# Inverse norms of layer 1 taken from the finished rows of layer 0, by way of DRAM

**Profile.** One profiled execution on the slowest core, in us unless ns is written; L12 is line 12 of the kernel. 1 busy time (PEld: TensorE's weight loads), 2 busy tenths in 40 slices (PEclk: granted clock), 3 DMA queues, 4 the chain that ended last, 5 costly groups with the idle time before them and its releaser, 6 DMA issues.

```text
span 938.1 us, 16029 instructions; the slowest of 8 cores (934.6 to 938.1 us)
## 1 busy us (share of the span) xinstructions
PE 916.6 (98%) x4575; PEld 435.8 (46%) x4666; DVE 589.0 (63%) x993; ACT 426.0 (45%) x1103; POOL 425.2 (45%) x376
## 2 busy tenths in 40 slices
PE   6989999999999999999999999999999999999997
PEld 4544444444444444444444444444444444444443
DVE  3566687968868786886845455463545644555435
ACT  4263554463463535445264354544535355353312
POOL 5332435543543444435546463543535535355342
PEclk9999999999999999999999999999999999999999
DMA  9998343656575144425969534243243333331142
GB/s 186 170 212 236 113 125 120 116 121 172 88 197 141 71 135 108 162 68 116 223 157 195 143 111 135 70 133 113 100 127 116 111 89 120 106 135 46 56 147 112
DMA packets 59622, 122.03 MB, mean 130 GB/s; under 512 B 7680, under 2 KB 36608, under 8 KB 59536
## 3 DMA queue, kind: packets, MB, share of 16 engines
q1 hardware_dynamic: 54208, 104.09, 37.8%
q0 software_dynamic: 5328, 16.91, 11.7%
HBM read 104.33 MB, written 33.56 MB: 147 GB/s over the span
## 4 chain that ended last, share of the span: by engine, by line
PE 85%; DMA 4%; issue 3%; DVE 3%; ACT 2%; POOL 1%; DVEq 0%; SPq 0%; POOLq 0%; ACTq 0%
PE psG L455 51%; PE psO L591 20%; PE psG L556 11%; DMA ring<-x 2%; DMA Win<-win 2%; PE psG L569 1%; PE psG L591 1%; DVE tmpw L802 1%; ACT xs L627 1%; DVE hT L736 1%; POOL small L961 0%; ACT tmpo L702 0%; PE psG L533 0%; ACT xs L619 0%; ACT xs L635 0%
## 5 line engine op out<-in xcount | busy, mean ns | idle before, releaser
L455 PE MATMUL psG<-hT,Win 128*128 128x512 bf16 (+1 forms) x2531 | 566.5, 377 | 4.0 <-issue 0.4
L455 PEld LDWEIGHTS psG<-hT,Win 128*128 128x128 bf16 x2592 | 251.1, 98 | 285.1 <-issue 6.2
L997 POOL TENSOR_TENSOR ring<-ring,tmpo 128x1024 f32<-128x1024 f32 x60 | 147.5, 2458 | 85.6 <-DVE tmpo L927 85.5
L702 ACT ACTIVATE tmpo<-psO 128x1024 f32<-128x1024 f32 x60 | 61.2, 1020 | 123.6 <-PE psO L591 123.6
L591 PE MATMUL psO<-Wout,yT 128*128 128x512 bf16 x506 | 115.4, 379 | 0.3
L556 PE MATMUL psG<-Wv,hT 128*128 128x512 bf16 x504 | 112.5, 379 | 0.4
L991 POOL TENSOR_TENSOR small<-small 128x1 f32<-128x1 f32 x64 | 41.6, 650 | 155.8 <-DVE small L903 152.9
L627 ACT ACTIVATE xs<-ring,small 128x256 bf16<-128x256 f32 x224 | 93.5, 498 | 26.3 <-POOL small L961 26.3
L591 PE MATMUL psO<-Win,yT 128*128 128x512 bf16 x450 | 103.8, 379 | 0.7
L675 ACT ACTIVATE vbuf<-psG,small 128x512 bf16<-128x512 f32 x64 | 46.3, 773 | 118.9 <-DVE small L840 118.9
L986 POOL TENSOR_TENSOR yT<-tmpa,tmps 128x512 bf16<-128x512 f32 x64 | 80.6, 1270 | 32.9 <-DVE tmps L846 32.5
(11 more groups left out here) (86 smaller groups left out, 774.2 us busy)
## 6 DMA issues: line engine op xcount, KB each, us to landing
ring<-x SPq DMA_DIRECT2D x72, 512.0 KB, 5.9
ring<-x SPq DMA_DIRECT2D x224, 128.0 KB, 4.1
x<-ring SPq DMA_DIRECT2D x32, 512.0 KB, 3.5
out<-ring SPq DMA_DIRECT2D x31, 512.0 KB, 2.8
Win<-win POOLq DMA_DIRECT2D x8, 512.0 KB, 14.1
Win<-winz POOLq DMA_DIRECT2D x8, 512.0 KB, 13.1
Wout<-wout POOLq DMA_DIRECT2D x4, 512.0 KB, 25.0
Wv<-winv POOLq DMA_DIRECT2D x4, 512.0 KB, 14.6
```

Of the source, the lines that this page charges most:

```text
L455: i = e.matmul(out=dst, lhsT=Win[:, slot, dk, :], rhs=rhs[:, dk, :], start=(dk == 0), stop=(dk == 7))
L702: e.activation(out=tmpo[nOut[s] % 2][:, :], in_=pso(k, j), func=AF.Square, scale=RD, accum_out=c_pss(k, j)).then_inc(a_po, 1)
L997: e.tensor_tensor(out=x_in[:, :], in0=x_in[:, :], in1=tmpo[n % 2][:, :], op=ALU.add).then_inc(g_add, 1)
```

**Old kernel.**

- time, median of 3 runs: 937.9 us (937.64 to 938.8)
- the profiled execution's own time: 939.62 us
- its span on the slowest core (core 0): 938.1 us
- spans of the 8 cores: 934.6 to 938.1 us
- busy: PE, DVE, ACT, POOL: 916.6, 589.0, 426.0, 425.2 us
- DMA: 122.03 MB
- granted TensorE clock: 0.996 to 0.998 of full speed

**Computes.**

```python
def rmsnorm(x, g):
    y = xf * lax.rsqrt(jnp.mean(xf * xf, axis=-1, keepdims=True) + EPS)
    return (y * g.astype(jnp.float32)).astype(x.dtype)

def reference(...):
    for i in range(DEPTH):                      # DEPTH = 2
        h = rmsnorm(x, pre_norm[i])
        m = even_layer(h, ...) if i % 2 == 0 else odd_layer(h, ...)
        x = x + rmsnorm(m, post_norm[i])
    return x
```

**Modification.** Each of layer 0's finished rows is squared whole by ACT (`sqn`) with one sum for each position, one output projection after the row's addition: (p, 0) after out(p, 1), (p, 1) after out(p, 2), (p, 2) after out(p, 3), and (p, 3) after the first `out` of the next tile (`end`). The squares themselves go to buffers that are idle then: `vbuf`, which only layer 1 uses, and for the last five rows `xpbuf`. POOL makes the four inverse norms of a tile (`rn`), SP stores them to DRAM (`rst`, 128 x 4), and eight tiles later loads them in four DMAs in the layout that `pre` reads (`rld`, at the start of iteration n - 1). For tiles 8 to 15 `sq`, `ssum` and `var` fall away. `pre` waits for the row and for the norms instead, and itself for the `xs` buffer. A residual row's buffer in the ring now goes back only after its square too.

```diff
         def nxt(*kinds):
-            return [] if last else [(kind, n, i) for kind, i in kinds]
+            return [] if last else [(kind, n, i) for kind, i in kinds
+                                    if n < NT or kind not in ("sq", "ssum", "var")]
+
+        def own(u, q=p):
+            return [("sqn", q, u)] if 0 <= q < NT else []
...
-        head = []
+        head, end, done = [], [], []
         if k >= 2:
             head += [("st", k - 2, 3)]
+            if k - 2 < NT:
+                end = own(3, k - 2)
+                done = [("rn", k - 2, 0), ("rst", k - 2, 0)]
+        if NT <= n < NB:
+            head += [("rld", n, 0)]
         head += nxt(("ldp", 2), ("ldp", 3))
...
-            st += [("B", k, 0)] + prv(("out", 0)) + nxt(("ssum", 0), ("var", 0)) + prv(("pvar", 0)) + [("conv", k, 0)]
+            st += [("B", k, 0)] + prv(("out", 0)) + end + nxt(("ssum", 0), ("var", 0)) + prv(("pvar", 0)) + [("conv", k, 0)]
...
-            st += prv(("out", 1), ("pvar", 1)) + nxt(("sq", 2)) + prv(("pst", 1)) + mid2
+            st += prv(("out", 1), ("pvar", 1)) + own(0) + done[0:1] + nxt(("sq", 2)) + prv(("pst", 1)) + mid2 + done[1:]
...
-            st += prv(("out", 2), ("pvar", 2)) + [("conv", k, 2)] + [("rsum", 2, 0)] * (k == 2) + [("cterm", 3, 0)] * (k == 3)
+            st += prv(("out", 2), ("pvar", 2)) + own(1) + [("conv", k, 2)] + [("rsum", 2, 0)] * (k == 2) + [("cterm", 3, 0)] * (k == 3)
...
-            st += prv(("out", 3), ("pvar", 3)) + [("conv", k, 3)] + prv(("pst", 3)) + [("B", k, 3)]
+            st += prv(("out", 3), ("pvar", 3)) + own(2) + [("conv", k, 3)] + prv(("pst", 3)) + [("B", k, 3)]
...
+        sq_to = lambda k, u: vbuf[:, u, :] if (k, u) < (NT - 2, 3) else xpbuf[u][:, 0:512].bitcast(BF16)
...
-        nXs = nSq
+        nXs = nPre
...
                 else:
                     e.wait_ge(*stored["st", k, u])
+                    if k < NT:
+                        e.wait_ge(a_sqn, nSqn["sqn", k, u])
...
+                if kind == "rst":
+                    e.wait_ge(g_rn, nRn["rn", k, 0])
+                    e.dma_start(out=rn_d[k, :, :], in_=c_nr(k)).then_inc(s_rst[par(k)], 16)
+                if kind == "rld":
+                    e.wait_ge(s_rst[par(k)], 16 * ((k - NT) // 2 + 1))
+                    if k >= NT + 2:
+                        e.wait_ge(a_xs, nPre["pre", k - 2, 3])
+                    for a in range(4):
+                        e.dma_start(out=c_r(k, 0, 16)[32 * a:32 * a + 32, :].rearrange("j (g u) -> j g u", g=4),
+                                    in_=rn_d[k - NT, :, :].rearrange("(g j) u -> j g u", j=32)
+                                    ).then_inc(s_rld[par(k)], 16)
...
+                elif kind == "sqn":
+
+                    e.wait_ge(g_add, nOut["out", k, j])
+                    if nSqn[s] > 4:
+                        e.wait_ge(a_sqn, nSqn[s] - 4)
+                    if k >= 2:
+                        e.wait_ge(g_rn, nRn["rn", k - 2, 0])
+                    if (k, j) >= (NT - 2, 3):
+                        e.wait_ge(d_xh, len(realB))
+                    e.activation(out=sq_to(k, j), in_=row("ldr", k, j)[:, :], func=AF.Square, scale=RD,
+                                 accum_out=c_nss(k, j)).then_inc(a_sqn, 1)
...
-                    e.wait_ge(g_r, nVar[var_of(k, j)])
+                    if k < NT:
+                        e.wait_ge(g_r, nVar[var_of(k, j)])
+                    else:
+                        e.wait_ge(*loaded("ldp", k, j))
+                        e.wait_ge(s_rld[par(k)], 64 * ((k - NT) // 2 + 1))
+                        q = next(q for q in nXs if nXs[q] == nXs[s] - 4)
+                        e.wait_ge(d_tr, nTr["tr", q[1], q[2]] - 4 * NPE - 1)
...
+                elif kind == "rn":
+                    nss = small[:, 354 + par(k) * 8:358 + par(k) * 8]
+                    e.wait_ge(a_sqn, nSqn["sqn", k, 3])
+                    e.tensor_scalar(out=nss, in0=nss, scalar1=EPS, scalar2=0.0, op0=ALU.add,
+                                    op1=ALU.add).then_inc(g_neps, 1)
+                    e.wait_ge(g_neps, nRn[s])
+                    if k >= 2:
+                        e.wait_ge(s_rst[par(k)], 16 * (k // 2))
+                    e.tensor_tensor(out=c_nr(k), in0=nss, in1=neghalf(4), op=ALU.pow).then_inc(g_rn, 1)
```

50 lines of the change are left out of this document (29 added, 21 removed).

**Forecast.** PE, busy 98% of the span, was taken as the bound: 16 `ssum` steps at 0.14 us take 2.24 us off and nothing is added, so the median goes from 937.9 to 935.7 us, range 934.7 to 939.0.

**Effect.** The kernel needs nearly the same time, 0.18% less.

| | kernel before | changed kernel |
|---|---|---|
| median of the runs, us | 938.2 | 936.7 |
| profiled execution, its span, us | 939.6, 938.1 | 936.7, 935.1 |
| ratio, with its 95% interval | | 0.9982 [0.9976, 0.9989] |

The changed kernel is faster by 1.5 us in the medians, by 1.0 to 2.3 by the interval; that is less than the 1.9 us that the prediction took for the least to be told from no change, and the interval rests on 22 runs of each. The ratio leaves out one execution of the kernel before and three of the changed one, 1024 to 1127 us long, in which half of the chip ran at a lower granted clock. The forecast was 2.24 us, 935.7. Sign and range were right, but three tenths of the gain are missing, and 936.7 lies outside the forecast's own spread of 935.0 to 936.5 (0.3 of the 1.0 us between 935.7 and 936.7 is the kernel before itself, which has 938.2 here instead of 937.9).

The account below looks back on a forecast made before the run.

Parts of the forecast that it names:

- Bound and price: PE, busy 98% of the span, bounds the kernel; 16 `ssum` steps at 0.14 us each take off 2.24 us.
- rival (2): Small matmul `ssum` on PE is cheaper than it looks: 0.8 us saved for 16, 937.1 us; chance 0.05.
- PE waits for no bank in layer 1, so nothing follows: Banks freed by `ssum` in the rotation of six: no unit gets its bank later, effect zero.
- margins for the borders of layer 0: Room of `gm` against PE: 2.0 us at tile 6, 1.7 at tile 3, 0.3 at tile 4.
- Nothing is added: Whole kernel: only the 2.24 us of `ssum` comes off; added work on ScalarE, GpSimd and SP's queue costs zero.
- rival (1): Layer 0 gives the gain back, squares passing into `gm` or ldp(5, 3) keeping its latency: 938.0 us; chance 0.20.
- a pitch above 57.1 us: Sign of being wrong: V's pitch in layer 1, forecast to fall from 57.32 to 57.04 us.
- Squares on ScalarE: 32 `sqn` of 1.15 us, 37 us in iterations 1 to 9: zero taken, 0 to 2.3 us as the bound.
- Loads and the backlog: SP's queue, layer 0: ldp(5, 3) issued later, at about 253.7, but backlog of the 16 queues sets its landing: no stall.
- the other end: ldp(5, 3) keeps its 17.1 us latency and its last part lands at 272.7, 2.3 us beyond 270.4.
- `rst` and `rld`: Stores 2.5 us, a tile's four loads 3 to 10.1 us; margin ahead of pre(8, 0) 2.8 to 10 us.

Follow-up runs that it names:

- e9: Changed kernel with four already met waits added to VectorE's stream in each of tiles 9 to 15: 935.57 us, ratio 0.9977 to the kernel before.
- e3: Kernel before without layer 1's `ssum` and `var`, all squares kept and nothing stored, loaded or held longer: ratio 0.9984 to the kernel before.
- e7: Changed kernel with each `sqn` square on ScalarE made twice: ratio 0.9994 to the kernel before.
- e4: Changed kernel with eight already met waits added to VectorE's stream, four at tile 9 and four at tile 10: ratio 0.9979 to the kernel before.
- e8: Kernel before with 48 already met waits (96 were meant) added to VectorE's stream at LayerNorm V's bias, tiles 9 to 14: ratio 0.9996 to the kernel before.
- e11: Kernel before with 96 already met waits added to VectorE's stream, 16 behind the first variance step of each of tiles 10 to 15: ratio 1.0004.
- e5: Changed kernel with eleven already met waits added to VectorE's stream, six at tile 9 and five at tile 10: ratio 0.9978 to the kernel before.

**Why the prediction was right, and where not.**

**Bound and price.** TensorE's own queue was the bound, and the only thing on it that the change removes is `ssum`. Its price of 0.14 us was read from the pair's start to the next start; the pitch fell by 0.27 for two, and e9 shows 2.21 us for all 16. Right, and e3 shows that, beside the instructions removed from VectorE, nothing else in the change moves the time. One number beside it was wrong: a tile has not 128 short matmuls but 32, eight steps of S with four. With their 0.055 us each, 256 x 0.216 + 32 x 0.055 = 57.1 us, which is the pitch without `ssum`, so the argument against rival (2) gets stronger by it.

**"PE waits for no bank in layer 1, so nothing follows": wrong.** This step failed. That TensorE shows no wait there doesn't say by how much. V(k, 0) starts 0.31 us after VectorE's L904 (L855) ends, and 0.25 is the least: the margin was 0.06 us at each of the borders from tile 9 on. What held VectorE up by 0.35 at a border came out as 0.29 on the path. I gave margins for the borders of layer 0 only, where `gm` is the link, and none for those of layer 1.

**"Nothing is added": wrong by 0.65 us.** The sum took the tail and layer 1 to be free of any effect but the 16 steps. Removing 32 instructions from VectorE counted as hidden, because their work was hidden. What they did besides was to fill places in the stream: without them two late ones fell on the path, 0.29 at tile 12 and 0.36 in the tail. No rival named this. The range held the time because it had been made wide for rival (1), which did not come: that much is luck. The prediction's own sign of being wrong, a pitch above 57.1 us, did show, with 57.33 at tile 11; the first pitch of 57.13 is above it too, but there the kernel before has 57.43 against its 57.31.

**Squares on ScalarE: right.** `gm` against TensorE at the borders of layer 0 moved by 0.03 us at most. TensorE's group and `gm` of tiles 3 and 4 in the changed kernel:

```profile
176.72 7.50 PE L484 MATMUL psG<-hT,Win 128*128 128x512 bf16 x34
178.19 2.19 DVE L790 TENSOR_SCALAR hT<-hT,cstA 128x512 bf16<-128x512 bf16 x8
...
232.25 9.93 PE L484 MATMUL psG<-hT,Win 128*128 128x512 bf16 x44
235.15 2.19 DVE L790 TENSOR_SCALAR hT<-hT,cstA 128x512 bf16<-128x512 bf16 x8
```

`gm` stands 1.47 and 2.90 us behind TensorE's B, where the earlier trace rows gives 1.45 and 2.91, and tile 2's stall is 0.21 as there. So the zero was right, the first stage lost its 0.26 us for two `ssum` and nothing came back, and rival (1) with a square passing into `gm` is out. The first S of layer 1, the other thin place that e7 found, was not among the places that I weighed.

**Loads and the backlog: right.** The four quarter loads of ldp(5, 3) in the changed kernel, then the first of the row's four squares and ssum(5, 1), as in the earlier trace rows:

```profile
L407 SPq DMA_DIRECT2D ring<-x x4: 312/503/672, 252.3 to 253.9; - x4
...
DMA to landing us min/median/max: 11.8/11.9/12.7
...
266.72 0.42 ACT L643 ACTIVATE xs<-ring 128x256 bf16<-128x256 f32 x1
...
270.64 0.28 PE L562 MATMUL psG<-small,cst_sb 128*128 128x8 f32 x2
```

This core is 1.4 us ahead of the one in the earlier trace rows (ssum(5, 1) at 270.64 and 272.04). So the loads were issued 2.5 + 1.4 = 3.9 us later in the kernel's course, as forecast, took 11.8 to 12.7 us instead of 15.9 to 17.1, and the last landed at 253.9 + 12.7 = 266.6, 0.1 ahead of the square. On the clock of the earlier trace rows that is 268.0, where it was 251.4 + 17.1 = 268.5: the landing stayed, as it would if a backlog sets it, and the 2.3 us of the other end didn't come. On core 4 alone TensorE lost 0.2 us at ssum(5, 1), behind a quarter of ldp(5, 2) that took 20.4 us, and that core is not the slowest.

**`rst` and `rld`: right in result, off in price.** The stores of a tile's four columns and the loads back, by their DMA lines:

```profile
L381 SPq DMA_DIRECT2D rn<-small x8: 361/518/2150, 172.3 to 563.9; - x8
...
DMA to landing us min/median/max: 5.8/7.7/18.9
...
L387 SPq DMA_DIRECT2D small<-rn x32: 320/456/942, 407.7 to 804.2; - x32
...
DMA to landing us min/median/max: 1.8/2.9/15.1
...
422.36 3.29 ACT L674 ACTIVATE xs<-ring,small 128x256 bf16<-128x256 f32 x8
```

A store took 7.7 us against my 2.5, a load 2.9. The first four loads were issued from 407.7 to 409.4 and landed within 4.0, by 413.4, and pre(8, 0) reads them at 422.36: 9 us to spare, inside the 2.8 to 10 of the prediction.

**What to carry to other kernels.**

Price a step on the bounding engine from start to start, at the place where it stands: a small matmul in two passes cost 0.14 us alone behind a large one and 0.23 more as the second of two. Where no wait shows, measure the margin all the same, from the end of the releasing instruction to the start of the released one, and compare it with the least that this pair shows anywhere; here it was 0.06 us at every border of layer 1 from tile 9 on. When a change removes or adds instructions on VectorE, hidden ones too, expect a shift of the late places in its stream, a few tenths of a microsecond up or down (other engines were not tested), and before crediting or blaming the change for such an amount, repeat it with the count restored by empty instructions.

**What was not expected of the hardware.**

On VectorE the instruction whose number is 59 beyond a multiple of 128, counted by the records of the trace with waits included, starts some 0.35 us late where nothing queued ahead hides it: 443, 699, 955 and 2235 in both kernels, 1723 in the changed one, 1851 in e4, 2107 in e8, 2363 in e11. It cost time only where VectorE was on the path or within 0.35 us of it. The kernels e4, e5, e9 and e11 move it by the number of instructions alone.

What the engine does there was not tested, but the record has something that bears on it. The profile lists DMA packets of a kind "instruction"; the changed kernel's page:

```profile
q14 instruction: 46, 0.38, 0.2%
```

That is 46 packets of 8192 bytes (0.38 MB / 46), and VectorE, ScalarE, GpSimd and SyncE have 2256 + 1780 + 1017 + 744 = 5797 instructions, waits included, or 45.3 times 128. On core 7 a packet starts 0.7 to 3.4 us behind the late starts at 262.17, 352.92, 558.34, 682.05 and 926.75, and 6.9 us behind the one at 174.51. So the instructions seem to come in portions of 128, and a step from one portion to the next is an explanation of the late ones that would fit. The records don't say which engine a packet is for, and no run shows that VectorE waited for one or excludes another cause. The Trainium skill, "Perfetto Trace Analysis", section "Sequencer-only Instruction (DRAIN, etc)", puts the fetch and decode of an instruction ahead of the start that the profiler reports. By that, a late fetch would look like this gap that nothing ends; no run here ties the gap to a fetch. Waits that are already met cost VectorE 0.07 us each, and they are enough to move it.
